# Stick-breaking attention masked inside its scan, and eight panels of modulation computed on VectorE in the feed-forward stage before

### What does this kernel compute?

```python
c_act = jax.nn.silu(c)
for layer in range(DEPTH_2):
    mod = c_act @ ada_w[layer] + ada_b[layer]
    shift1, scale1, gate1, shift2, scale2, gate2 = jnp.split(mod[:, None, :], 6, axis=-1)
    h = rms_norm_2(x, norm_mix[layer]) * (1.0 + scale1) + shift1
...
    x = x + gate1 * y
    h = rms_norm_2(x, norm_mlp[layer]) * (1.0 + scale2) + shift2
    x = x + gate2 * (jnp.square(jax.nn.relu(h @ mlp_w1[layer])) @ mlp_w2[layer])
...
def stick_breaking_attention(q, k, v):
...
        mask = (kpos[None, :] < qpos[:, None])[None, None]
        log_beta = jax.nn.log_sigmoid(z)
        log_one_minus = jnp.where(mask, log_beta - z, 0.0)
        later = lax.cumsum(log_one_minus, axis=3, reverse=True) - log_one_minus
        w = jnp.where(mask, jnp.exp(log_beta + later), 0.0)
        outs.append(jnp.einsum('bhqk,bhkd->bhqd', w, vb))
```

### Which lines change?

The mask is no longer added to the scores. The scan of a unit becomes state = state x (1 - beta) + start, where `start` holds a one at the key just before the query's own position and zeros elsewhere, so that the state is zero for keys that the query doesn't see. The sixteen chunks of the modulation leave the attention: SyncE loads them in feed-forward 0 into two buffers of their own, and VectorE multiplies each by the activations of `c`, column by column, and adds up over the chunks. In the projection stage a selector matrix sums the eight panels over the partitions on TensorE; the fold, the bias, the transposes, the store and the gate's load are moved to that stage. The loops over the quarters of feed-forward 0 are unrolled on SyncE and VectorE.

```diff
+def mod_take_dve(c, dve, j):
+    if j >= PANEL * STICK_MOD:
+        return
+    p, h = j // PANEL, j % PANEL
+    dve.wait_ge(c.given_loaded[j % 2], 16 * ((GIVEN + j) // 2 + 1))
+    for k in range(CK):
+        scale, rows, total = c.silu[:, h * CK + k, PANELS - 1:PANELS], c.late_in[:, j % 2, k], c.late_sums[p]
+        if h == 0 and k == 0:
+            x = dve.tensor_scalar(total, rows, scale, None, ALU.mult)
+        else:
+            if k == 0:
+                dve.wait_ge(c.given_taken, GIVEN + j)
+            x = dve.scalar_tensor_tensor(total, rows, scale, total, ALU.mult, ALU.add)
+        if k < CK - 1:
+            linked(c, dve, x)
+    x.then_inc(c.given_taken, 1)
+def mod_take_load(c, sp, j):
+    if j >= PANEL * STICK_MOD:
+        return
+    if j >= 2:
+        sp.wait_ge(c.given_taken, GIVEN + j - 1)
+    sp.dma_start(c.late_in[:, j % 2], ada_source(c, 1, SCAN_MOD * PANEL + j)).then_inc(c.given_loaded[j % 2], 16)
+def mod_select_pe(c, pe, part):
+    pe.wait_ge(c.given_taken, GIVEN + part.chunks)
+    pe.wait_ge(c.silu_zero, 5)
+    for first in range(0, part.count, CK):
+        for g in range(CK):
+            p = first + g
+            mm = pe.matmul(c.bank[part.bank][g * GROUP:g * GROUP + GROUP, :],
+                           c.selector[:, STICK_MOD - 1 - p:STICK_MOD - 1 - p + GROUP], c.late_sums[p],
+                           start=first == 0, stop=first + CK == part.count, skip_group_check=True)
+    mm.then_inc(c.given_added, 1)
...
@@ phase_mlp
+            mod_take_load(c, sp, 0)
+            mod_take_load(c, sp, 1)
+            for n in range(LOADED, n_chunks + LOADED):
+                load_chunk(c, sp, W + n, (W + n) % RING, static_source(c, W + n))
+                q, j = n // QUARTER, n % QUARTER
+                for late in {7: (2, 3), 1: (-1,), 3: (0,), 5: (1,)}.get(j, ()):
+                    mod_take_load(c, sp, 5 * q + late)
...
                 for p in range(2):
                     low_of(2 * p + 2)
                     low_of(2 * p + 3)
+                    for late in ((0, 1), (2,))[p]:
+                        if not last_phase:
+                            mod_take_dve(c, dve, 5 * i + late)
                     dve.wait_ge(c.relu_ready, i * 2 + (done + p + 3))
...
                 for j in range(6, 10):
                     low_of(j)
+                    if not last_phase and j % 2:
+                        mod_take_dve(c, dve, 5 * i + 3 + j // 9)
...
@@ phase_qkv
+            pool.memset(c.start[:, :], 0.0).then_inc(started, 1)
+            pool.wait_ge(started, 1)
+            pool.affine_select(out=c.start[:, :], in_=c.start[:, :], compare_op=ALU.not_equal, fill=1.0, base=P - 1,
+                               pattern=[[-1, S]], channel_multiplier=1).then_inc(started, 1)
...
+                if p == 1:
+                    dve.wait_ge(c.given_added, GIVEN // PANEL + 1)
+                    dve.tensor_copy(part.sums, c.bank[part.bank]).then_inc(c.summed, 1)
+                if p == 2:
+                    mod_bias_dve(c, dve, part)
+                if p == 3:
+                    mod_keep_dve(c, dve, part, 2)
...
             for h in range(2):
                 first_panel(1, h)
+            mod_select_pe(c, pe, part)
             for p in range(panels):
...
+                if p == 1:
+                    mod_fold_pe(c, pe, part)
+                if p == 2:
+                    mod_turn_pe(c, pe, part, 2)
...
@@ phase_stick
-                mod_chunk(c, pe, part, u)
                 if u >= 2:
                     mix(u - 2)
...
             flip(units - 1)
-            mod_fold_pe(c, pe, part)
             first_half(0, 1, first_used)
...
-            mod_turn_pe(c, pe, part, 2)
...
-                act.wait_ge(covered, u + 1)
+                act.wait_ge(scored, ATTENDED + u + 1)
...
-            mod_passed(c, act, c.high_ready, part)
-            mod_store_act(c, act, part)
             high(c, act, W)
             keep_high(units - 1)
             high(c, act, W + 1)
-            act.wait_ge(c.mod_stored, part.stored)
-            gate_load(c, act, 1)
...
-                x = dve.tensor_tensor_scan(later[:, j, S - w:S][:, ::-1], rest[:, u % 2, j, 0:w][:, ::-1],
-                                               c.ones[:, 0:w], 1.0, ALU.mult, ALU.mult)
+                x = dve.tensor_tensor_scan(later[:, j, 0:w][:, ::-1], rest[:, u % 2, j, 1:w + 1][:, ::-1],
+                                               c.start[:, S - w:S][:, ::-1], 0.0, ALU.mult, ALU.add)
...
-            cover(0)
             for u in range(units):
-                if u + 1 < units:
-                    cover(u + 1)
                 weigh(u)
```

More of the change, by code:

```diff
@@ L484, in phase_in @@
     c_loaded = c.sem("c_loaded")
-    silu_zero = c.sem("silu_zero")
+    silu_zero = c.silu_zero = c.sem("silu_zero")
     silu_step = c.silu_step = c.sem("silu_step")
@@ L504, in phase_in @@
     outs = [c.qka[:, 0], c.qka[:, 1], c.va, c.qkb[:, 0], c.qkb[:, 1], c.vb]
-    given_loaded = [c.sem(f"given_loaded{i}") for i in range(2)]
+    given_loaded = c.given_loaded = [c.sem(f"given_loaded{i}") for i in range(2)]
     c.given_taken = c.sem("given_taken")
-    given_added = c.sem("given_added")
+    given_added = c.given_added = c.sem("given_added")
     selector = c.mod_cols[:, 1, 0:PANELS - 1 + GROUP]
@@ L1953, in make_second @@
     c.first_ss = c.sb("first_ss", [P, TT], ctx=c.two)
+    c.selector = c.sb("late_selector", [P, STICK_MOD - 1 + GROUP], ctx=c.two)
     c.x_ready = c.sem("x_ready")
@@ L2006 @@
 SECOND = (("w_in_ab_2", 14), ("mod1c", PANEL * SCAN_MOD - BEFORE), ("w_out_ab_2", 4), ("mlp0", 32),
-          ("w_qkv_2", 12), ("out_c_first", 2), ("mod1b", PANEL * STICK_MOD), ("out_c_last", 2), ("mlp1", 32))
+          ("w_qkv_2", 12), ("out_c_first", 2), ("out_c_last", 2), ("mlp1", 32))
 AB_ORDER = (0, 1, 2, 3, 4, 6, 5)
@@ L2019, in static_source @@
                 return ada_source(c, 1, BEFORE + k)
-            if name == "mod1b":
-                return ada_source(c, 1, SCAN_MOD * PANEL + k)
             if name in ("mlp0", "mlp1"):
@@ L2038, in taken_whole @@
         if k < count:
-            return k >= 0 and name in ("mod1b", "mod1c")
+            return k >= 0 and name == "mod1c"
         k -= count
@@ L2752, in phase_mlp @@
         al = c.sb(f"act_l{layer}", [P, KT, S], F32R, ctx=local)
+        if layer == 0:
+            c.late_in = c.sb("late_in", [P, 2, CK, COLS], ctx=local)
+            late = c.sb("late_sums", [P, STICK_MOD - 2, COLS], ctx=local)
+            c.late_sums = [late[:, p] for p in range(STICK_MOD - 2)] + [c.gate[:, 0, h * COLS:h * COLS + COLS]
+                                                                        for h in range(2)]
         def panel_banks(p):
@@ L2761, in load, with _ @@
                            mlp_source(c, layer, i + q, j))
[L2763 to L2769, removed]
-                    load_chunk(c, sp, W + n, (W + n) % RING, static_source(c, W + n))
+            if last_phase:
+                with sp.Fori(0, QUARTERS - 1) as i:
+                    for j in range(LOADED, QUARTER):
+                        load(i, 0, j)
+                    for j in range(LOADED):
+                        load(i, 1, j)
+                for n in range(n_chunks - QUARTER + LOADED, n_chunks):
+                    load_chunk(c, sp, W + n, (W + n) % RING, static_source(c, W + n))
+                return
+            mod_take_load(c, sp, 0)
[5 more added lines that the diff above has]
+                    mod_take_load(c, sp, 5 * q + late)
+        @block.gpsimd
+        def _(pool):
+            if layer == 0:
+                pool.memset(c.selector[:, :], 0.0).then_inc(c.silu_zero, 1)
+                pool.wait_ge(c.silu_zero, 4)
+                pool.memset(c.selector[:, STICK_MOD - 1:STICK_MOD], 1.0).then_inc(c.silu_zero, 1)
         @block.scalar
@@ L2820, in quarter @@
                     low_of(j)
-            with dve.Fori(0, QUARTERS - 1) as i:
-                quarter(i, True)
+                    if not last_phase and j % 2:
+                        mod_take_dve(c, dve, 5 * i + 3 + j // 9)
+            if last_phase:
+                with dve.Fori(0, QUARTERS - 1) as i:
+                    quarter(i, True)
+            else:
+                for i in range(QUARTERS - 1):
+                    quarter(i, True)
             quarter(QUARTERS - 1, not last_phase)
@@ L2882, in phase_qkv @@
     qk_kept = c.qk_kept = c.sem("qk_kept")
-    masked = c.sem("unseen_step")
+    started = c.sem("start_step")
     cm = c.sbctx
@@ L2887, in phase_qkv @@
     c.kt = c.sb("kt", [P, KT, S], ctx=cm)
-    c.unseen = c.sb("unseen", [P, P], ctx=cm)
-    c.ones = c.sb("ones_sb", [P, S], ctx=cm)
+    c.start = c.sb("start_sb", [P, S], ctx=cm)
     block = c.block
@@ L2898, in phase_qkv @@
         squared = c.h[:, :, :].rearrange("p m n -> p (m n)")
+        part = ModPart(c, 1, SCAN_MOD, STICK_MOD, 4, c.late_sums[1][0:STICK_MOD], c.late_sums[0], "mod1b_")
         def split_with(p):
@@ L2906, in _ @@
```

(39 more changed lines are left out.)

### What did one profiled run look like?

How to read it: one execution, slowest core, us unless ns; L and a number is a source line. 1 busy time by engine, 2 the same in 40 slices (tenths; PEclk the granted TensorE clock), 3 DMA queues, 4 the chain that set the end, 5 groups by cost and what they waited for, 6 DMA issues and landing times. The chain is left out here.

```text
span 1843.8 us, 23805 instructions
## 1 busy us (share of the span) xinstructions
PE 1742.7 (95%) x9717; PEld 1066.8 (58%) x9718; DVE 799.2 (43%) x1123; ACT 504.0 (27%) x648; POOL 88.6 (5%) x101
## 2 busy tenths in 40 slices
PE   6999999999999989999899989899899999999999
PEld 6874763333333323333233333597799988569998
DVE  6878652212211212112121212566864467766454
ACT  4325411000010000001000000534644454555442
POOL 8400000000000000000000000202000000000000
PEclk9999999999999999999999999999999999999999
DMA  8779799999999999999999999964465545776551
GB/s 297 285 267 320 292 402 427 427 428 428 426 429 426 428 428 427 428 428 427 427 429 427 429 428 426 330 212 164 160 229 185 192 148 184 276 273 207 191 193 50
DMA packets 134512, 598.12 MB, mean 324 GB/s; under 512 B 17472, under 2 KB 17632, under 8 KB 109584
## 3 DMA queue, kind: packets, MB, share of 16 engines
q1 hardware_dynamic: 126912, 591.45, 81.1%
q10 hardware_dynamic: 6704, 3.15, 0.6%
q0 software_dynamic: 800, 2.11, 0.4%
HBM read 595.58 MB, written 1.11 MB: 324 GB/s over the span
## 5 line engine op out<-in xcount | busy, mean ns | idle before, releaser
L175 DVE TENSOR_TENSOR wl<-raw,wh 128x2048 fp32r<-128x2048 f32 x125 | 284.9, 2310 | 79.3 <-ACT wh L169 79.1
L169 ACT ACTIVATE wh<-raw 128x2048 fp32r<-128x2048 f32 x126 | 237.1, 1915 | 162.3 <-PE banks L217 101.9
L1540 DVE COPY hid<-banks 128x512 f32<-128x512 f32 x32 | 22.1, 691 | 505.8 <-PE banks L1487 505.8
L252 PE MATMUL banks<-xth,wh 128*128 128x256 f32 x800 | 225.1, 281 | 4.6 <-DVE xtl L690 3.8
L252 PE MATMUL banks<-xth,wl 128*128 128x256 f32 x800 | 224.1, 280 | 0.0
L252 PE MATMUL banks<-xtl,wh 128*128 128x256 f32 x800 | 224.1, 280 | 0.0
L1487 PE MATMUL banks<-moe_halves,xs 128*64 128x512 f32 x832 | 188.1, 597 | 10.1 <-DMA moe_halves<-in_w_exp_in 10.1
L252 PEld LDWEIGHTS banks<-xth,wh 128*128 128x128 f32 x800 | 150.9, 189 | 5.7 <-issue 4.7
L252 PEld LDWEIGHTS banks<-xth,wl 128*128 128x128 f32 x800 | 151.2, 189 | 0.0
L252 PEld LDWEIGHTS banks<-xtl,wh 128*128 128x128 f32 x800 | 150.6, 188 | 0.3
L1487 PEld LDWEIGHTS banks<-moe_halves,xs 128*64 128x64 f32 x832 | 56.4, 137 | 127.4 <-issue 101.7
(11 more groups left out here) (408 smaller groups left out, 2327.2 us busy)
## 6 DMA issues: line engine op xcount, KB each, us to landing
moe_halves<-in_w_exp_in SPq DMA_DIRECT2D x52, 2048.0 KB, 42.2
raw<-in_mlp_w SPq DMA_DIRECT2D x64, 1024.0 KB, 6.4
moe_left<-in_w_exp_in SPq DMA_DIRECT2D x26, 2048.0 KB, 39.3
raw<-in_w_exp_in SPq DMA_DIRECT2D x25, 2048.0 KB, 43.5
moe_halves<-in_w_exp_out SPq DMA_DIRECT2D x24, 2048.0 KB, 44.2
raw<-in_ada_w SPq DMA_DIRECT2D x38, 1024.0 KB, 7.2
moe_gates<-in_w_exp_in SPq DMA_DIRECT2D x13, 2048.0 KB, 40.9
raw<-in_w_exp_out SPq DMA_DIRECT2D x13, 2048.0 KB, 41.7
```

What stands on the lines that cost most here:

```text
L169: act.activation(c.wh[:, slot], c.raw[:, slot], ACT.Copy).then_inc(c.high_ready, 1)
L175: dve.tensor_tensor(c.wl[:, slot], c.raw[:, slot], c.wh[:, slot].bitcast(F32), ALU.subtract).then_inc(c.low_ready, 1)
L252: mm = pe.matmul(out, w[:, slot, k, cols], x[:, k0 + k, :], start=first and k == 0 and j == 0 and b % 2 == 0, stop=last and k == CK - 1 an ...
L1540: dve.tensor_copy(c.hid[:, 1, :], c.bank[hid_banks(c, par) + 1]).then_inc(it.up_kept, 1)
```

### How fast was the old version?

| what | value |
|---|---|
| time, median of 3 (1846.5 to 1847.19) | 1846.93 us |
| the profiled execution: span | 1843.8 us |
| TensorE busy | 1742.7 us (95%) |
| VectorE busy | 799.2 us (43%) |
| ScalarE busy | 504.0 us (27%) |
| granted TensorE clock, mean of every slice | 0.9 or more |
| 1390 to 1430 us (feed-forward 0): TensorE, VectorE, ScalarE busy | 40.0, 22.92, 17.79 us; DMA 198 GB/s |
| 1560 to 1587 us (projection) | 27.0, 19.3, 11.87 us; 189 GB/s |
| 1587 to 1628 us (attention units) | 39.33, 32.33, 25.91 us; 349 GB/s |
| 1628 to 1642 us (end of the attention) | 14.0, 7.38, 8.52 us; 285 GB/s |

### Faster or slower?

New time over old: 1.0059, so slower.

The changed kernel took 1858.55 us (median of 4 runs, 1855.03 to 1859.84) against 1846.82 us of the kernel before; the ratio is 1.0059, with a 95% interval of 1.0046 to 1.0071. It is slower. The profiled execution is the shortest of the four: 1855.03 us, span 1853.3 us, 9.5 us over the span before.

The account below looks back on a forecast made before the run. It took TensorE as nearly always busy, with a 5.01 us ring per pair of units in the attention. Attention -4.9, tail -1.5 and projection +3.8 gave -2.6 us: 1844.2 us, range 1840.5 to 1848.

Parts of the forecast that it names:

- the units were to lose 4.9 us: Attention: 4.6 us saved over seven pairs of units, and some 0.3 us at the start, where the mask stands.
- the tail was to lose 1.5: Tail, where TensorE runs without a gap: the fold (about 1.0 us) and the turn (0.4 us) leave, 1.5 us.
- the projection was to gain 3.8: Projection stage: fold and turn come back, selection adds 2.1 us; with changes between kinds of matmul it grows 3.8 us.
- feed-forward 0 stood at nothing: Feed-forward 0: VectorE's extra 48 us and the loads were to fit without loss, so no term in the sum.
- without the chunks the mixture is done before the weights are, so 0.7 us go from each pair: Attention: the transposes of the weights would no longer wait for chunk and mixture, saving 0.7 us per pair of units.
- the 4.35 that was predicted: Attention: time in us from one long scan to the next without the chunks, instead of 5.01.
- I expect no loss: Feed-forward stage: VectorE's products fall before waits for ReLU; squares may come 2 us later, products using them start 10 after.
- its rival: Feed-forward: VectorE's products push the first quarter's weight splits behind TensorE, stalling 2 us in three quarters: 1850; no separate chance.
- their terms: Projection: selection as two rounds of four products, 1.06 us each, so 2.1 us; fold about 1.0 us.
- the 0.4 of its own products: Projection: the turn, moved there from the tail, was counted at 0.4 us.
- The mask was right: Attention: mask stands ahead of the first long scan, elsewhere fills a VectorE gap; new scan as fast as the old.

### Why was the prediction wrong?

The main cause of the slower time: the change put 5.05 us of selection, fold and turn onto TensorE in the full projection stage, and the units of the attention, which were to pay for it, did not get shorter, because the chunk taken out of them had only filled a wait for VectorE: without it a pair of units took 5.02 us at full clock, against 5.01 with it. With the chunk gone TensorE was idle there, and its clock fell to half. On top of that VectorE's first two chunks stalled feed-forward 0, for 3.9 us with the lower clock behind the stall. In the profiled execution that is -0.6 + 3.9 + 5.05 + 1.1 = 9.5 us. In the terms of the prediction, the units were to lose 4.9 us and gained 3.8 (from the keys' transposes to the last long scan, at half clock), the tail was to lose 1.5 and lost 2.7, the projection was to gain 3.8 and gained 5.05, and feed-forward 0 stood at nothing and gained 3.9. With VectorE's chunks moved two places later and two products of the identity put into every unit to keep TensorE busy, 1.0015 of the time before was left, and the three stages of that trace add up to +1.8 us, which is the projection's 5.03 less the attention's 3.22.

- **The step that failed: "without the chunks the mixture is done before the weights are, so 0.7 us go from each pair".** The mixture had a second condition. It overwrites the bank from which VectorE still has to take the low part of the mixture before, and VectorE took that behind the weighing. In the kernel before, the low part was done at 1603.82 us and the chunk ended at 1603.98, so the chunk was what one saw in front of the mixture. With nine products of the identity put once ahead of the units, and as long as the clock stayed at 1.00, the transposes of the weights started 2.72 us after the scan, against 2.71 with the chunk, and TensorE stood idle for 1.39 us where the chunk had been. In the kernel mended as above, with the low part taken between scan and weighing and nothing else changed, the pair fell from 5.02 to 4.41 us, close to the 4.35 that was predicted, and the time from 1847.01 to 1843.55 us. The size was right; it lay behind a wait that the prediction had not followed.
- **Not foreseen: the clock.** The prediction had the clock constant. In the attention without chunks it was granted at 0.50, that is 1.2 instead of 2.4 GHz, for some 34 us, and a pair took 5.73 us. With four or two products of the identity in every unit the clock stayed at 1.00 and the stage took 65.87 or 64.59 us instead of 68.91; before the change it had taken 67.81. Filling only the 2 us gap ahead of the units put the fall off by some 13 us, but didn't prevent it.
- **"I expect no loss" in feed-forward 0 was wrong for the first quarter, and right for the rest.** VectorE's products cost 751 ns, as predicted, but the prediction had the squares come 2 us later: the first chunk's load arrived 4.26 us after VectorE was free for it, and the square of the first ReLU stood behind two chunks, at 1351.77 instead of 1344.94. That DMA is half idle holds for the stretch from 1390 to 1430 us of the kernel before (198 GB/s), not for the start of the stage: from 1340 to 1346 us its DMA was busy throughout, at 354 GB/s, and with the change at 397. The prediction named this stall as its rival, with 2 us in each of three quarters; it came once, 2.2 us, with the clock at 0.50 behind it. In the run with four products of the identity in every unit the stall came without the fall of the clock, and the stage took 188.57 us instead of 190.05. With each chunk two places later the stage took 186.09 us, 186.12 before the change, so the chunks' 46 us of work on VectorE (56 operations of 0.75 us and 8 of 0.48) and 16 MB more of loads were free there.
- **The projection was undersized: 3.8 predicted, 5.05 measured.** Selection 2.05 and fold 1.17 were near their terms; the turn cost 1.82 instead of the 0.4 of its own products, because it waits 1.21 us for the bias, which VectorE adds behind the normalisation of the queries.
- **The tail was right in kind and better than its term:** 2.7 us less behind the last long scan, where 1.5 were counted for fold and turn. The last chunk of the units, 1.07 us long, had stood ahead of the first output product and wasn't counted; that product now starts 1.0 us earlier against the last long scan.
- **The mask was right:** alone, it left the time at a ratio of 0.9999 (0.9990 to 1.0009).

What stays open: the three other runs of the changed kernel were 2 to 5 us longer than the profiled one, and no trace of them exists. It would fit if the clock fell or came back elsewhere in them: the attention took 68.91 us in the trace of the changed kernel, and 72.00 in that of the kernel with VectorE's chunks two places later, where the clock came back 10 us later. That is not shown. Why the clock falls behind one wait and not behind another like it is open as well.

### What carries over to other kernels?

Before work is taken out in front of a wait, look for every condition of the instruction behind it: what ended last hides what would have ended next, and here the second one came at the same time. Work that fills a wait of TensorE, as the chunk did here, is free where it is and dear where TensorE is full, and taking it out may cost the clock as well. Where an engine in program order gets extra work, its first piece stands behind a load that has only just been issued; put it where the load has had time, and behind what others wait for.

### What did the runs show of the hardware?

- The granted clock showed only 1.00 and 0.50, with values between them where a stretch straddles the change, and no single wait decided it. Behind a wait of 2.18 us in feed-forward 0 it fell to 0.50 in the trace of the changed kernel, and behind one of 2.50 us in the run with nine extra products once ahead of the units; behind the same wait of 2.27 us it stayed at 1.00 in the run with four extra products in every unit. In the attention of the run with the nine products it fell at 1613.1 us with no wait over 1.62 us ahead of it in the units; TensorE had been busy 7.14 of 10 us and then 0.38 of 2. With two extra products in every unit, 8.61 of 10 us, it stayed at 1.00. The Trainium skill, "TensorE: Matmul & The Clock Gate", Part 1, says that the gate's trace events show just these two levels, apart from a limit that needs three busy cores of a die. The traces agree on the two levels. The Trainium skill, in the same part, says that the moment at which the gate switches isn't tied to the kernel's start and so varies. It fits that the clock fell behind one wait and not behind its like, and that it came back about 40 us behind the start of the keys' transposes in one trace and about 50 in another.
- A scan with product and sum took as long as one with two products: 1.27 us for two of 256 columns, in the kernel before and in the run with the mask alone moved into the scan.
